# Gathering the tokens of the first two experts into two PSUM banks in turn

## Chip, cores, metric

One NeuronCore of a Trainium2 chip runs the whole program. The metric is the device time of one execution in microseconds (us), as the median of several runs.

## What is computed

A trunk of two layers over 256 tokens of width 1024, batch 1, all in float32. Layer 0 mixes with mLSTM and gated linear attention and has a dense SwiGLU; layer 1 mixes with retention and RWKV-7 and has eight SwiGLU experts, of which each token uses two. The change lies at the start of the experts:

```python
logits = (h @ router).astype(jnp.float32)
top_val, top_idx = lax.top_k(logits, TOP_K)            # TOP_K = 2 of N_EXPERTS = 8
top_w = jax.nn.softmax(top_val, axis=-1)
gate = jnp.sum(jax.nn.one_hot(top_idx, N_EXPERTS) * top_w[..., None], axis=-2)
for e in range(N_EXPERTS):                             # D_FF = 3584
    out = out + gate[..., e:e + 1] * swiglu(h, w_gate[e], w_up[e], w_down[e])
return rms_norm(x + out, final_norm_g)
```

## The kernel before

The program is a chain of blocks; in each block the engines run lists of their own and meet through semaphores. Float32 values that meet in the big products are split in two float32r parts, hi and lo, and each product is three matmuls (hi with hi, lo with hi, hi with lo; lines 2161 to 2163).

The last block, `moe` (line 2478), begins with the routing (`route_scalar`, `route_tensor`, `route_vector`). TensorE transposes the residual so that tokens lie on the partitions: PSUM banks 0 and 1 hold the first 128 tokens, banks 2 and 3 the other 128, each bank one half of the 1024 columns. VectorE scales them in place, ScalarE copies them to `rows_hi`, VectorE subtracts to `rows_lo`. `rest_of_rows(0)` (line 2099) does this for the left halves, which are banks 0 and 2, and brings the semaphore `rows_split` to 2; `rest_of_rows(1)` brings it to 4.

Each expert works on at most 128 tokens, picked by a product with a one-hot matrix, `hot_now`. Experts are gathered in pairs. One pair takes eight groups (`GATHERS`): group q makes two of the eight 128-row tiles of the tokens, from `rows_hi` if q is even and from `rows_lo` if it is odd. A group is four matmuls of 256 columns (line 2331) that fill one bank, and one ScalarE copy of that bank to `tok_hi` or `tok_lo` (`keep_tokens`, line 2189). All groups use bank 0, so group q waits until the copy of group q-1 is done (semaphore `tok_kept`, line 2326), and the copy waits for its group (`gathered`).

For the first pair of experts the list of TensorE is (lines 2397 to 2405): wait for `rows_split` 2, group 0, the seeding, then groups 1 to 7, with a wait for `rows_split` 4 ahead of group 4. The seeding (`seed`, line 2072) adds the residual to the output accumulators: eight float32 matmuls against the identity, which the trace shows as sixteen, into banks 4 and 5. It raises `seeded`, on which SyncE waits before it loads weight half 13 into the tile `res` (line 1963). Then the first expert starts; it waits for all eight copies (line 2346). Later pairs are gathered in between the pieces of the expert before them.

The expert weights stream through a ring of 14 slots of 1 MB (a "half"). Each half makes two pieces. For each piece ScalarE makes `w_hi` (line 2149) and VectorE `w_lo` (line 2155); four pieces can be ahead of TensorE. A piece is six matmuls of 512 columns. SyncE may refill a slot once VectorE is done with it. Before the first copy of tokens, ScalarE has in its list the exponentials of the routing (line 2041), a table load (line 2042) and the copies of weight pieces 2 and 3.

Down projections write banks 2 and 3, gate and up projections banks 0 and 1, the output accumulates in banks 4 to 7.

Of the kernel before, what the change touches and what calls it, by code (L numbers as in the profile page):

```python
# [26 lines left out]
P = 128  # L27
# [7 lines left out]
CAP = 128  # L35
# [1881 lines left out]
HALVES = 2 * len(ORDER)  # L1917
PIECES = 2 * HALVES
GATHERS = 8
PAIR = 2  # L1920


# [56 lines left out]
def token_pairs(part, q):  # L1979

    return part[:, 2 * q:2 * q + 2, :, :].rearrange("p k e t -> p (k e t)")
# [201 lines left out]
def pass_scalar(k, x, act, p):  # L2183

    x0, n0 = E * p, (E + 1) * p

    def keep_tokens(e, q):
        act.wait_ge(x.gathered, 4 * x0 + q + 1 + 4 * e)
        act.copy(token_pairs(x.tok_hi if q % 2 == 0 else x.tok_lo, q // 2), k.bank(0)).then_inc(x.tok_kept, 1)  # L2189

    def keep_output(e, d):
        act.wait_ge(x.piece_used, X_SPLIT + PIECES * x0 + PIECES * e)
        act.wait_ge(x.out_done, FREE + 2 * n0 + d + 2 * e)
        act.copy(x.y_hi[:, :], k.bank(2 + d)).then_inc(x.y_hi_done, 1)

    def around(j, e, gathers=False):

        if j in (X_SPLIT, 2 * X_SPLIT):
            keep_output(e, j // X_SPLIT - 1)
        for c in range(FC):  # L2200
            if j == last_piece("gate", c) + X_SPLIT:
                act.wait_ge(x.piece_used, X_SPLIT + PIECES * x0 + last_piece("gate", c) + 1 + PIECES * e)
                act.wait_ge(x.turned, FREE + FC * x0 + c + FC * e)
                act.activation(x.hid[:, :], k.bank(0), ACT.Silu).then_inc(x.gate_kept, 1)
            if j == turn_after(c) + X_SPLIT:
                act.wait_ge(x.turned, FREE + FC * x0 + c + 1 + FC * e)
                act.copy(x.hid_hi[:, c % 2, :], k.bank(1)).then_inc(x.hid_hi_done, 1)
        if j == TABLE_AFTER + X_SPLIT:
            act.wait_ge(x.hot_turned, x0 + 1 + e)
            act.wait_ge(x.out_done, FREE + 2 * n0 + 2 + 2 * e)  # L2210
            act.copy(x.scatter_now[:, :], k.bank(0)[:, 0:T]).then_inc(x.scatter_ready, 1)
        for q in range(GATHERS if gathers else 0):
            if j == GATHER_FROM + q + X_SPLIT:
                keep_tokens(e + 1, q)

    if p:
        for j in range(X_SPLIT):
            expert_hi(k, x, act, p, 0, j)
    else:
        act.sem_inc(x.gate_kept, FREE)  # L2220
    for q in range(GATHERS):
        keep_tokens(0, q)
    def pair(first):
        for i in range(PAIR):
            for j in range(X_SPLIT, PIECES + X_SPLIT):
                around(j, first + i, i == PAIR - 1)
                expert_hi(k, x, act, p, first + i, j)

    if p:
        with act.Fori(0, E - PAIR, PAIR) as first:  # L2230
            pair(first)
    else:
        for first in range(0, E - PAIR, PAIR):
            pair(first)
    for j in range(X_SPLIT, PIECES + X_SPLIT):
        around(j, E - PAIR)
        expert_hi(k, x, act, p, E - PAIR, j)
    for j in range(X_SPLIT, PIECES):
        around(j, E - 1)
        expert_hi(k, x, act, p, E - 1, j)  # L2240
# [76 lines left out]
def pass_tensor(k, x, pe, p):  # L2317

    x0, n0 = E * p, (E + 1) * p

    def gather(e, q):

        if q == 0:
            pe.wait_ge(x.hot_ready, x0 + PAIR + e)
        else:
            pe.wait_ge(x.tok_kept, 4 * x0 + q + 4 * e)
        src = x.rows_hi if q % 2 == 0 else x.rows_lo
        for i in range(2):
            kt = 2 * (q // 2) + i
            for a in range(TH):  # L2330
                ins = pe.matmul(k.bank(0)[:, i * PAIR * CAP:(i + 1) * PAIR * CAP], src[:, a, kt * P:(kt + 1) * P],  # L2331
                                x.hot_now[:, a, :, :].rearrange("p e t -> p (e t)"), start=a == 0, stop=a == 1)
        ins.then_inc(x.gathered, 1)

    def weigh(e, i):

        pe.wait_ge(x.hid_ready, FREE + FC * x0 + FC * e)
        pe.wait_ge(x.now_ready, x0 + PAIR - i + e)
        for a in range(TH):
            ins = pe.matmul(k.bank(1)[:, 0:1], x.hot_now[:, a, i, :].bitcast(F32), x.now[:, a, 1, i:i + 1], start=a == 0, stop=a == 1)  # L2340
        ins.then_inc(x.weighed, 1)

    def expert(e, i, gathers):

        if i == 0:
            pe.wait_ge(x.tok_kept, 4 * x0 + GATHERS + 4 * e)
        for j in range(PIECES):
            kind, c = ORDER[j // 4]
            if j == first_piece("up", 0):
                pe.wait_ge(x.weight_ready, x0 + 1 + e)  # L2350
            if j % 4 == 0 and kind == "down":
                pe.wait_ge(x.hid_ready, FREE + FC * x0 + c + 1 + FC * e)
                if c == 0:
                    pe.wait_ge(x.y_ready, 2 * n0 + 2 + 2 * e)
            elif j % 4 == 0 and (c or kind == "up"):
                pe.wait_ge(x.gate_kept if kind == "gate" else x.hid_ready, FREE + FC * x0 + c + FC * e)
            if j == first_piece("gate", 4):
                pe.wait_ge(x.scatter_ready, n0 + 2 + e)
            pe.wait_ge(k.lo_ready, PIECES * x0 + j + 1 + PIECES * e)
            hi, lo = x.w_hi[:, j % X_SPLIT, :], x.w_lo[:, j % X_SPLIT, :]  # L2360
            for n in range(2):
                cols = slice(n * CH, (n + 1) * CH)
                if kind == "down":
                    f = j % 4
                    hid = slice(f * CAP, (f + 1) * CAP)
                    ins = expert_three(pe, k.bank(2 + n), x.hid_hi[:, c % 2, hid], x.hid_lo[:, c % 2, hid], hi[:, cols], lo[:, cols],
                                       c == 0 and f == 0, c == FC - 1 and f == MF - 1)
                else:
                    kt = 2 * (j % 4) + n
                    ins = expert_three(pe, k.bank(0 if kind == "gate" else 1), x.tok_hi[:, kt, i, :], x.tok_lo[:, kt, i, :], hi[:, cols],  # L2370
                                       lo[:, cols], kt == 0, kt == KT - 1)
            ins.then_inc(x.piece_used, 1)
            for c in range(FC):
                if j == turn_after(c):
                    pe.wait_ge(x.multiplied, FREE + FC * x0 + c + 1 + FC * e)
                    for f in range(MF):
                        ins = pe.transpose(k.bank(1)[:, f * CAP:(f + 1) * CAP], x.hid[:, f * P:(f + 1) * P], k.c("ident"))  # L2377
                    ins.then_inc(x.turned, 1)
            if j in SCATTER_AFTER:
                d = SCATTER_AFTER.index(j)  # L2380
                pe.wait_ge(x.y_ready, 2 * n0 + d + 1 + 2 * e)
                pe.wait_ge(x.scatter_ready, n0 + 1 + e)
                scatter(k, x, pe, d).then_inc(x.out_done, 1)
            if j == TABLE_AFTER:
                pe.wait_ge(x.gate_kept, FREE + FC * x0 + 4 + FC * e)
                for a in range(TH):
                    ins = pe.transpose(k.bank(0)[:, a * CAP:(a + 1) * CAP], x.hot_now[:, a, i, :].bitcast(F32), k.c("ident"))  # L2387
                ins.then_inc(x.hot_turned, 1)
            for q in range(GATHERS if gathers else 0):
                if j == GATHER_FROM + q:  # L2390
                    if q == 0:
                        pe.wait_ge(x.gate_kept, FREE + FC * x0 + FC + FC * e)
                    gather(e + 1, q)
            if j == WEIGH_AFTER:
                weigh(e, i)

    if p == 0:
        pe.wait_ge(x.rows_split, 2)
        gather(0, 0)
        pe.wait_ge(x.places_kept, 1)  # L2400
        seed(k, x, pe, 0)
        for q in range(1, GATHERS):
            if q == GATHERS // 2:
                pe.wait_ge(x.rows_split, 4)
            gather(0, q)
    else:
        for q in range(GATHERS):
            gather(0, q)
    if p:
        with pe.Fori(0, E - PAIR, PAIR) as first:  # L2410
            for i in range(PAIR):
                expert(first + i, i, i == PAIR - 1)
    else:
        for e in range(E - PAIR):
            expert(e, e % PAIR, e % PAIR == PAIR - 1)
    for i in range(PAIR):
        expert(E - PAIR + i, i, False)
# [202 lines left out]
```

## Time and profile before

| | us |
|---|---|
| median of 3 runs (lowest, highest) | 1661.64 (1659.46, 1661.84) |
| profiled execution, own time | 1660.96 |
| its span, first to last instruction | 1659.2 |
| PE busy in the span | 1578.7 (95%) |
| VectorE busy | 1288.3 (78%) |
| ScalarE busy | 1060.6 (64%) |
| HBM read | 440.32 MB, 266 GB/s over the span |

PE is TensorE's matmuls and PEld its weight loads, DVE is VectorE, ACT is ScalarE, POOL is GpSimd, SP is SyncE; SPq is the queue that issues the transfers. An L with a number is a line of the kernel. A row of a timeline begins with its start and its length in us and ends, in brackets, with the idle time before it and what ended that. The granted clock of TensorE is given as a share of its full 2.4 GHz; 0.50 is 1.2 GHz. Each execution was taken from a run of its own, so the span and a sum made in it stand beside that run's time, 1660.96.

### The profile page before, as it was taken

Reading aid. Unit: us, or ns where it says so; the run is one execution under the profiler, and the core shown is the slowest. Engines: PE = TensorE matmul, PEld = TensorE weight load, DVE = VectorE, ACT = ScalarE, POOL = GpSimd, SP = SyncE. Lnnn points to the kernel's source line nnn. Section 1 sums busy time; section 2 is a strip of 40 time slices with the busy share of each in tenths; the row PEclk is TensorE's granted clock in tenths of the full one; section 3 lists DMA queues with packets and bytes.
Section 4 is the critical chain, followed back from the end, with each engine's and each line's share of the span. In section 5 each row is a group of like instructions: output and inputs, shape, how many; then the busy total and the mean of one; then the engine's idle time right before and its main releaser. Section 6 shows DMA issues by size and latency. Waiting matters only on the chain.

```text
span 1659.2 us, 25899 instructions
## 1 busy us (share of the span) xinstructions
PE 1578.7 (95%) x10456; PEld 1380.9 (83%) x10456; DVE 1288.3 (78%) x1395; ACT 1060.6 (64%) x1219; POOL 23.6 (1%) x32
## 2 busy tenths in 40 slices
PE   5989999999799978999999999999999999999997
PEld 4869999999699967788888888888888888888885
DVE  5976655554685454699898899998999898899996
ACT  3636544443643233687778777778777778787785
POOL 0000000000003000000000000000000000000000
PEclk9999999999899987899999999999999999999999
DMA  6424455454532107999999999999999999999970
GB/s 208 153 103 146 176 187 192 165 203 143 180 103 104 52 15 295 339 367 378 356 372 359 334 371 364 367 368 353 346 375 375 353 372 340 356 371 371 350 294 27
DMA packets 193079, 443.07 MB, mean 267 GB/s; under 512 B 10416, under 2 KB 11712, under 8 KB 192960
## 3 DMA queue, kind: packets, MB, share of 16 engines
q1 hardware_dynamic: 192960, 441.40, 73.9%
q8 instruction: 85, 1.39, 0.3%
q14 instruction: 34, 0.28, 0.0%
HBM read 440.32 MB, written 1.05 MB: 266 GB/s over the span
## 4 chain that ended last, share of the span: by engine, by line
PE 60%; ACT 1%; DVE 0%; issue 0%; DVEq 0%; ACTq 0%
PE ps L2161 19%; PE ps L2163 18%; PE ps L2162 18%; PE ps L2377 1%; PE ps L2331 1%; PE ps L2424 1%; PE ps L2059 0%; PE ps L2075 0%; PE ps L2340 0%; PE ps L2054 0%; ACT moe_tok_lo L2189 0%; ACT moe_tok_hi L2189 0%; PE ps L2464 0%; ACT moe_w_hi L2149 0%; PE ps L2387 0%
## 5 line engine op out<-in xcount | busy, mean ns | idle before, releaser
L2155 DVE TENSOR_TENSOR moe_w_lo<-ring_more,moe_w_hi 128x1024 fp32r<-128x1024 f32 x336 | 402.2, 1223 | 42.8 <-ACT moe_w_hi L2149 39.1
L2149 ACT CAST moe_w_hi<-ring_more 128x1024 fp32r<-128x1024 f32 x336 | 348.7, 1051 | 68.4 <-PE ps L2163 67.2
L2155 DVE TENSOR_TENSOR moe_w_lo<-ring,moe_w_hi 128x1024 fp32r<-128x1024 f32 x288 | 347.1, 1223 | 41.8 <-ACT moe_w_hi L2149 37.9
L2161 PE MATMUL ps<-moe_w_hi,moe_tok_hi 128*128 128x512 f32 x896 | 355.2, 396 | 0.7 <-ACT moe_tok_lo L2189 0.7
L2163 PE MATMUL ps<-moe_w_lo,moe_tok_hi 128*128 128x512 f32 x896 | 350.0, 391 | 0.0
L2162 PE MATMUL ps<-moe_w_hi,moe_tok_lo 128*128 128x512 f32 x896 | 349.4, 390 | 0.0
L2149 ACT CAST moe_w_hi<-ring 128x1024 fp32r<-128x1024 f32 x288 | 299.8, 1050 | 65.3 <-PE ps L2163 65.1
L365 ACT CAST ev_w_hi<-ring 128x1024 fp32r<-128x1024 f32 x120 | 125.2, 1047 | 163.4 <-PE ps L411 160.9
L370 DVE TENSOR_TENSOR ev_w_lo<-ring,ev_w_hi 128x1024 fp32r<-128x1024 f32 x120 | 146.5, 1223 | 106.4 <-ACT ev_w_hi L365 105.9
L2163 PEld LDWEIGHTS ps<-moe_w_lo,moe_tok_hi 128*128 128x128 f32 x896 | 168.6, 188 | 36.2
L2161 PEld LDWEIGHTS ps<-moe_w_hi,moe_tok_hi 128*128 128x128 f32 x896 | 168.8, 188 | 34.1 <-ACT moe_tok_lo L2189 1.0
L2162 PEld LDWEIGHTS ps<-moe_w_hi,moe_tok_lo 128*128 128x128 f32 x896 | 168.9, 188 | 33.5
L409 PE MATMUL ps<-ev_h_hi,ev_w_hi 128*128 128x256 f32 x640 | 184.0, 287 | 5.6 <-DVE ev_w_lo L370 5.1
L410 PE MATMUL ps<-ev_h_lo,ev_w_hi 128*128 128x256 f32 x640 | 182.4, 285 | 0.0
L411 PE MATMUL ps<-ev_h_hi,ev_w_lo 128*128 128x256 f32 x640 | 182.4, 285 | 0.0
L2161 PE MATMUL ps<-moe_w_hi,moe_hid_hi 128*128 128x512 f32 x448 | 175.9, 393 | 0.0
L2163 PE MATMUL ps<-moe_w_lo,moe_hid_hi 128*128 128x512 f32 x448 | 174.6, 390 | 0.0
L2162 PE MATMUL ps<-moe_w_hi,moe_hid_lo 128*128 128x512 f32 x448 | 174.6, 390 | 0.0
L409 PEld LDWEIGHTS ps<-ev_h_hi,ev_w_hi 128*128 128x128 f32 x640 | 122.8, 192 | 7.7 <-DVE ev_w_lo L370 5.9
L410 PEld LDWEIGHTS ps<-ev_h_lo,ev_w_hi 128*128 128x128 f32 x640 | 122.8, 192 | 0.1
L411 PEld LDWEIGHTS ps<-ev_h_hi,ev_w_lo 128*128 128x128 f32 x640 | 122.8, 192 | 0.0
L2163 PEld LDWEIGHTS ps<-moe_w_lo,moe_hid_hi 128*128 128x128 f32 x448 | 84.1, 188 | 18.0
(400 smaller groups left out, 2197.9 us busy)
## 6 DMA issues: line engine op xcount, KB each, us to landing
ring<-in_o_moe_w_gate_dram SPq DMA_DIRECT2D x64, 1024.0 KB, 6.9
ring_more<-in_o_moe_w_down_dram SPq DMA_DIRECT2D x64, 1024.0 KB, 6.5
ring_more<-in_o_moe_w_up_dram SPq DMA_DIRECT2D x56, 1024.0 KB, 6.1
ring<-in_o_moe_w_up_dram SPq DMA_DIRECT2D x48, 1024.0 KB, 6.7
ring_more<-in_o_moe_w_gate_dram SPq DMA_DIRECT2D x48, 1024.0 KB, 6.7
ring<-in_o_moe_w_down_dram SPq DMA_DIRECT2D x32, 1024.0 KB, 6.0
res<-in_o_moe_w_down_dram SPq DMA_DIRECT2D x16, 1024.0 KB, 6.7
ring<-in_e_w_in_dram SPq DMA_DIRECT2D x7, 2048.0 KB, 8.6
```

What stands on the lines that cost most here:

```text
L365: act.copy(part(self.w_hi), src).then_inc(self.hi_ready, 1)
L370: engine.tensor_tensor(part(self.w_lo), src, part(self.w_hi).bitcast(F32), ALU.subtract).then_inc(self.lo_ready, 1)
L409: pe.matmul(out, a_hi, b_hi, start=start, stop=False, skip_group_check=True)
L410: pe.matmul(out, a_hi, b_lo, start=False, stop=False, skip_group_check=True)
L411: return pe.matmul(out, a_lo, b_hi, start=False, stop=True, skip_group_check=True)
L2149: act.copy(x.w_hi[:, j % X_SPLIT, :], expert_slot(k, j // 2)[:, j % 2 * PIECE:(j % 2 + 1) * PIECE]).then_inc(x.hi_ready, 1)
L2155: dve.tensor_tensor(x.w_lo[:, j % X_SPLIT, :], expert_slot(k, j // 2)[:, j % 2 * PIECE:(j % 2 + 1) * PIECE], x.w_hi[:, j % X_SPLIT, :].bit ...
L2161: pe.matmul(out, x_hi, hi, start=start, stop=False)
L2162: pe.matmul(out, x_lo, hi, start=False, stop=False)
L2163: return pe.matmul(out, x_hi, lo, start=False, stop=stop)
L2331: ins = pe.matmul(k.bank(0)[:, i * PAIR * CAP:(i + 1) * PAIR * CAP], src[:, a, kt * P:(kt + 1) * P], x.hot_now[:, a, :, :].rearrange("p e ...
L2377: ins = pe.transpose(k.bank(1)[:, f * CAP:(f + 1) * CAP], x.hid[:, f * P:(f + 1) * P], k.c("ident"))
```

## The change

Group q of the first pair of experts goes to bank 0 if q is even and to bank 2 if it is odd. With two banks, group q waits for the copy of group q-2 instead of q-1; groups 0 and 1 wait for no copy. Group 1 comes ahead of the seeding in TensorE's list. The copy of group q reads the same bank. The groups of later pairs, and of the second pass that runs only if an expert has more than 128 tokens, keep bank 0 and their waits.

```diff
+FIRST_BANKS = (0, 2)
@@ pass_scalar
-    def keep_tokens(e, q):
+    def keep_tokens(e, q, bank=0):
         act.wait_ge(x.gathered, 4 * x0 + q + 1 + 4 * e)
-        act.copy(token_pairs(x.tok_hi if q % 2 == 0 else x.tok_lo, q // 2), k.bank(0)).then_inc(x.tok_kept, 1)
+        act.copy(token_pairs(x.tok_hi if q % 2 == 0 else x.tok_lo, q // 2), k.bank(bank)).then_inc(x.tok_kept, 1)
...
     for q in range(GATHERS):
-        keep_tokens(0, q)
+        keep_tokens(0, q, 0 if p else FIRST_BANKS[q % 2])
@@ pass_tensor
-    def gather(e, q):
-
-        if q == 0:
+    def gather(e, q, banks=(0,)):
+
+        if q < len(banks):
             pe.wait_ge(x.hot_ready, x0 + PAIR + e)
         else:
-            pe.wait_ge(x.tok_kept, 4 * x0 + q + 4 * e)
+            pe.wait_ge(x.tok_kept, 4 * x0 + q + 1 - len(banks) + 4 * e)
...
-                ins = pe.matmul(k.bank(0)[:, i * PAIR * CAP:(i + 1) * PAIR * CAP], src[:, a, kt * P:(kt + 1) * P],
+                ins = pe.matmul(k.bank(banks[q % len(banks)])[:, i * PAIR * CAP:(i + 1) * PAIR * CAP], src[:, a, kt * P:(kt + 1) * P],
...
     if p == 0:
         pe.wait_ge(x.rows_split, 2)
-        gather(0, 0)
+        gather(0, 0, FIRST_BANKS)
+        gather(0, 1, FIRST_BANKS)
         pe.wait_ge(x.places_kept, 1)
         seed(k, x, pe, 0)
-        for q in range(1, GATHERS):
+        for q in range(2, GATHERS):
             if q == GATHERS // 2:
                 pe.wait_ge(x.rows_split, 4)
-            gather(0, q)
+            gather(0, q, FIRST_BANKS)
```

## Rows read from the trace of the kernel before

**Rows 1.** The page, the span in 40 slices: PE busy tenths, granted clock.

```profile
PE   5989999999799978999999999999999999999997
PEclk9999999999899987899999999999999999999999
```

**Rows 2.** Windows: stretch, length, busy us (count) per engine, clock, DMA share, GB/s.

```profile
700.00:900.00 200.00, 200.00 (x911) 165.47 (x910) 184.02 (x170) 158.67 (x170) 0.90 (x1) 1.00 1.01 370
...
1600.00:1640.00 40.00, 40.00 (x184) 33.12 (x183) 37.11 (x36) 31.62 (x35) 0.00 (x0) 1.00 0.19 76
```

**Rows 3.** Waits of PE from 640 us on: total us, times, longest.

```profile
PE ps L2331 <- ACT moe_tok_hi L2189: 2.5, 4, 0.7
PE ps L2331 <- ACT moe_tok_lo L2189: 2.1, 3, 0.8
```

**Rows 4.** Timeline of PE around the first gathering, groups 0, 1, 3, 4, 5.

```profile
652.80 1.22 PE L2331 MATMUL ps<-moe_hot_now,moe_rows_hi 128*128 128x256 f32 x4 [2.86 <-DVE moe_rows_lo L2103]
653.82 3.33 PE L2075 MATMUL ps<-consts,res 128*128 128x128 f32 x16
657.65 0.74 PE L2331 MATMUL ps<-moe_hot_now,moe_rows_lo 128*128 128x256 f32 x4 [0.50 <-ACT moe_tok_hi L2189]
...
660.48 1.23 PE L2331 MATMUL ps<-moe_hot_now,moe_rows_lo 128*128 128x256 f32 x4 [0.68 <-ACT moe_tok_hi L2189]
662.48 1.19 PE L2331 MATMUL ps<-moe_hot_now,moe_rows_hi 128*128 128x256 f32 x4 [0.77 <-ACT moe_tok_lo L2189]
664.34 1.23 PE L2331 MATMUL ps<-moe_hot_now,moe_rows_lo 128*128 128x256 f32 x4 [0.68 <-ACT moe_tok_hi L2189]
...
670.04 0.80 PE L2161 MATMUL ps<-moe_w_hi,moe_tok_hi 128*128 128x512 f32 x1 [0.68 <-ACT moe_tok_lo L2189]
```

**Rows 5.** Timeline of ScalarE and VectorE in the same stretch.

```profile
653.13 1.28 DVE L2103 TENSOR_TENSOR moe_rows_lo<-ps,moe_rows_hi 128x512 fp32r<-128x512 f32 x2
...
655.12 1.99 ACT L2149 CAST moe_w_hi<-ring 128x1024 fp32r<-128x1024 f32 x2
...
657.02 0.58 ACT L2189 CAST moe_tok_hi<-ps 128x512 fp32r<-128x512 f32 x1
...
658.43 0.59 ACT L2189 CAST moe_tok_lo<-ps 128x512 fp32r<-128x512 f32 x1 [0.83 <-PE ps L2331]
...
669.41 0.59 ACT L2189 CAST moe_tok_lo<-ps 128x512 fp32r<-128x512 f32 x1 [1.31 <-PE ps L2331]
669.89 0.59 ACT L2194 CAST moe_y_hi<-ps 128x512 fp32r<-128x512 f32 x1
```

**Rows 6.** Timeline of PE: inside the first expert, and a group between two pieces.

```profile
674.63 0.50 PE L2340 MATMUL ps<-moe_now,moe_hot_now 128*128 128x1 f32 x4
...
678.76 0.39 PE L2161 MATMUL ps<-moe_w_hi,moe_tok_hi 128*128 128x512 f32 x1
...
680.12 0.39 PE L2161 MATMUL ps<-moe_w_hi,moe_tok_hi 128*128 128x512 f32 x1
...
900.90 0.64 PE L2331 MATMUL ps<-moe_hot_now,moe_rows_hi 128*128 128x256 f32 x4
...
901.37 0.40 PE L2161 MATMUL ps<-moe_w_hi,moe_hid_hi 128*128 128x512 f32 x1
```

**Rows 7.** Windows as in rows 2, of stretches at either level of the clock.

```profile
656.80:660.20 3.40, 1.83 (x11) 1.23 (x10) 2.84 (x6) 1.74 (x4) 1.10 (x1) 0.99 1.05 386
660.40:670.00 9.60, 6.09 (x20) 4.65 (x20) 0.00 (x0) 2.97 (x7) 0.00 (x0) 0.50 1.04 401
670.04:673.50 3.46, 3.46 (x8) 2.81 (x9) 0.69 (x1) 0.87 (x2) 0.00 (x0) 0.50 1.03 390
...
480.00:490.00 10.00, 7.85 (x176) 7.61 (x175) 9.37 (x16) 4.24 (x6) 0.00 (x0) 1.00 0.39 146
```

**Rows 8.** SyncE's queue: timeline around the seeding, and its longest wait.

```profile
655.14 2.55 SPq L1972 DMA_DIRECT2D ring_more<-in_o_moe_w_down_dram  x1
...
657.73 1.23 SPq L1972 DMA_DIRECT2D res<-in_o_moe_w_down_dram  x1
...
SPq L1972 <- DVE moe_w_lo L2155: 526.1, 222, 12.0
```

## The prediction

> **What bounds the kernel now.** I start with the span in slices: PE is at 9 tenths from about 680 us to the end, and before that there are two dips of PE and of its clock [rows 1]. The stage of the experts is then read in wide windows. From 700 to 900 us PE is busy for 200.00 of 200 us at granted clock 1.00, while VectorE has 8% to spare and ScalarE 21% [rows 2]. The waits of PE from 640 us on say where it is not busy: seven waits between token groups, 4.6 us in all [rows 3]; no wait on weights is among them. So from the first matmul of the first expert at 670.04 [rows 4] the end hangs on PE's own work, and whatever lets that matmul start earlier moves the end by as much, unless the weights run out.
>
> The timeline of PE from 652.80 to 670.04 is the change's place. Group 0 and the seeding run back to back; groups 1 to 7 then run as a strict turn of matmuls and copy [rows 4]. At full clock one turn takes (660.48 - 657.65) / 2 = 1.42 us: 0.74 for the matmuls, then about 0.04, then 0.59 for the copy, then about 0.05 [rows 4, 5]. At half clock a turn takes (670.04 - 662.48) / 4 = 1.89 us. The clock is the second thing to see. It is 0.99 from 656.8 to 660.2, where PE is busy for 1.83 of 3.4 us, and then 0.50 through the remaining groups and up to about 673.5, after 3.5 us of solid work on the expert [rows 7]. So the gaps of the turns are paid for twice: as gaps, and as a clock that has fallen when the expert starts.
>
> **The change part by part.**
>
> Group 1 ahead of the seeding. Its matmuls need the left halves of `rows_lo`, the same event that releases group 0 (the row of group 0 names it) [rows 4]. At half clock a group holds PE for 653.82 - 652.80 = 1.02 us [rows 4], so the seeding starts at about 654.84. Before, the seeding's matmuls ended at 657.15, the last ones at full clock. The clock should rise where it did, near 656.7; by then (656.7 - 654.84) / 0.21 = 9 of its 16 matmuls are issued (0.21 = 3.33 / 16, the row of the seeding), the other 7 take half of that each, 0.7 us, and the seeding ends near 657.5. Group 2 can't start before 657.65 anyway, since the first copy ends at 657.60: ScalarE is on weight pieces until 657.11 and reaches its first copy only at 657.02 [rows 5]. So moving the group costs nothing; its cover is ScalarE's queue, and if the clock rose later it would cost up to 0.5 us. SyncE's half 13 waits for the seeding. It was issued at 657.73, right behind half 12, which held the queue until 657.69 [rows 8]. A seeding that ends at 657.5 is still ahead of that; at the latest it is 0.5 us behind, while that half is for pieces 26 and 27 of the expert.
>
> Two banks. The pair of banks has a turn of 1.42 us each at full clock, shifted against one another, if neither PE nor ScalarE is full. PE: a group between two pieces holds it for 901.37 - 900.90 = 0.47 us at full clock [rows 6], twice that is 0.94. ScalarE: two copies in a row start 669.89 - 669.41 = 0.48 us apart [rows 5], twice that is 0.96. Both fit. Going through it: copy 0 from 657.02, copy 1 right behind it to 658.09. Group 2 from 657.65, group 3 from 658.14, which waits for copy 1 and for PE at once. Then groups 4 and 6 follow group 2 at 1.42 and 2.84 us (659.07, 660.49) and groups 5 and 7 follow group 3 (659.56, 660.98). Group 7 ends its matmuls at 661.72, its copy at 662.35, and the expert starts at 662.4. With PE held 0.58 rather than 0.47 us by a group that follows an idle gap, it would be 662.5. The waits for `rows_split` 4 (done by 654.41 [rows 5]) and for `places_kept` are long over. I take 662.45, that is 7.6 us earlier than 670.04.
>
> The clock. In the new stretch the record of PE should show groups of 0.74 us at starts 0.5 and 0.9 apart, so about 1.3 of each 1.42 us busy, where the turns before had 0.74 of 1.42. The clock fell behind a stretch with 1.83 of 3.4 us busy, and stayed at 1.00 through a stretch with 7.85 of 10 us busy [rows 7]. The new stretch is nearer to the second, and I take it that the clock stays at full level into the expert. Then pieces 0 and 1, which took 674.63 - 670.04 = 4.59 us [rows 4, 6], take 2 x 1.36 us (680.12 - 678.76, six matmuls at full clock [rows 6]) and 0.1 for the start, 2.83 us. That gives 1.75 us more. Bounds: 0 if the clock has fallen by then, 1.75 if it stays up.
>
> A rule speaks against this step. The Trainium skill, page "TensorE: Matmul & The Clock Gate", section "A second HAM failure mode: psum-queue depth-cycling", names a kernel that cycled through PSUM banks, in which PE idled briefly between its groups often enough that the clock went to and fro between its levels. By that rule the 1.75 us would be lost, and the sum would be that of rival 1. The row from 656.8 to 660.2, after which the clock fell, agrees with it for a single bank [rows 7]; no row shows it for two.
>
> The weights. PE takes 1 MB per two pieces, 370 GB/s in the stretch from 700 us; from 656.8 to 673.5 the transfers ran at 386 to 401 GB/s [rows 2, 7]. Afterwards SyncE waited for VectorE 222 times, which is a ring that is full, and from 1600 to 1640 only 76 GB/s moved, since the last weights were in long before PE needed them [rows 2, 8]. The expert starts 9.3 us earlier; that takes some three of the fourteen halves off the lead. So it stays PE that bounds.
>
> Sum: 7.6 + 1.75 = 9.35 us. Made against the profiled execution's own time this is 1660.96 - 9.35 = 1651.6 us. That execution stands 0.7 us under the median of the runs shown, from which it would be 1652.3. I take 1651.9.
>
> **The rivals.**
>
> (1) The clock falls, or never rises, all the same. For it: the clock did fall right here, and the new stretch still has short gaps. At half clock a pair of groups holds PE for 2 x 1.02 = 2.04 us, which is more than a turn of 1.89. Group 2 then starts behind a seeding at half clock, at 658.2, group 6 at 662.3, group 7 at 663.3, its matmuls end at 664.5, its copy at 665.2. The gain is 4.8 us, and the expert's start stays slow: 1656.1. Against it: at half clock PE would have no idle time in these turns, and it was just such solid work that brought the clock up, both at the seeding and at the expert. Parts of the stretch at the low level would give times between 1651.6 and 1656.1.
>
> (2) The banks don't overlap: something else serialises the groups (a copy that can't run beside the writes to another bank). Only group 1 is then gained, one turn of 1.42 to 1.89 us: 1659.3. Against it: copy and matmuls of different banks already run side by side in the routing and in each expert.
>
> (3) The transfers become the bound, so that the earlier start is waited for later. Then the end is set by the stream of weights, which nothing in the change moves forward: no change, 1661.0. For it: the DMA share is 1.01 from 700 to 900 [rows 2]. Against it: the waits of SyncE and the empty queue near the end.
>
> (4) Slower. The same stream bounds, and in addition the seeding ends up to 1.0 us later, with half 13 and everything in SyncE's queue behind it, and PE, waiting for weights now and then, loses its clock. One fall costs what the start of the expert shows, 1.75 us [rows 4, 6]; 1661.0 + 1.0 + 2 x 1.75 = 1665.5. It decides only if the supply is under PE's 370 GB/s; the 386 to 401 GB/s [rows 7] are above it.
>
> **How the numbers follow.** Forecast 83% (1651.9, by itself 1650.1 to 1653.9: the runs shown lie 1.5 us under and 0.9 us over the profiled one, and 0.5 to 1.4 us go to a stretch partly at half clock). Rival 1 8%, 1656.1 and what lies near it. Rival 2 3%, rival 3 3%, rival 4 3%. The range 1650.0 to 1655.5 holds the forecast and the partly slow cases and leaves out the full rival 1 and the others, under 2 in 10. A measurement of this kernel can tell about 0.2%, 3.3 us, from no change. Forecast and rival 1 are faster by more: 91%. Rivals 2 and 3 are within: 6%. Rival 4 is slower: 3%.
>
> **What would show each step.** In the timeline of the kernel after: group 1 starts about 1 us behind group 0, ahead of the seeding; group 2 starts at about 657.65, just behind the first copy; later groups come in pairs with 1.4 us from pair to pair, and each lasts 0.74 us, not 1.2. The granted clock is 1.00 from 657 us through the start of the expert, whose first matmul starts near 662.45. PE waits for copies about 1 us in all rather than 4.6 and 0.7, and never for `w_lo`. The window from 700 us on looks as before. The prediction is wrong if the clock is 0.50 between 660 and 666, if a wait of PE or ScalarE for weights shows up after 700, or if two copies in a row are more than 0.7 us apart.

## The result and the profile after

| | before | after |
|---|---|---|
| median of 5 runs (lowest, highest), us | 1659.57 (1656.34, 1661.84) | 1648.53 (1646.80, 1652.88) |
| profiled execution: own time, span | 1660.96, 1659.2 | 1652.88, 1651.1 |

The ratio is 0.9935, with a 95% interval of 0.9914 to 0.9956: faster, by 10.8 us at a level of 1659.57, and between 7.3 and 14.3. The time lies 1.5 us under the range, which began at 1650.0. The profiled execution of the changed kernel is the slowest of its five.

The timeline of PE in the changed kernel, its first fence, answers to [rows 4]; ScalarE's, in the second, to [rows 5]. The new lines are numbered one higher (2332 is the group, 2190 the copy, 2076 the seeding, 2162 the first matmul of a piece).

```profile
653.95 1.22 PE L2332 MATMUL ps<-moe_hot_now,moe_rows_hi 128*128 128x256 f32 x4 [2.86 <-DVE moe_rows_lo L2104]
654.97 1.05 PE L2332 MATMUL ps<-moe_hot_now,moe_rows_lo 128*128 128x256 f32 x4
655.82 2.87 PE L2076 MATMUL ps<-consts,res 128*128 128x128 f32 x16
658.79 0.75 PE L2332 MATMUL ps<-moe_hot_now,moe_rows_hi 128*128 128x256 f32 x4
659.37 0.64 PE L2332 MATMUL ps<-moe_hot_now,moe_rows_lo 128*128 128x256 f32 x4
660.30 0.71 PE L2332 MATMUL ps<-moe_hot_now,moe_rows_hi 128*128 128x256 f32 x4 [0.29 <-ACT moe_tok_hi L2190]
660.85 0.64 PE L2332 MATMUL ps<-moe_hot_now,moe_rows_lo 128*128 128x256 f32 x4
661.69 0.73 PE L2332 MATMUL ps<-moe_hot_now,moe_rows_hi 128*128 128x256 f32 x4 [0.20 <-ACT moe_tok_hi L2190]
662.26 0.66 PE L2332 MATMUL ps<-moe_hot_now,moe_rows_lo 128*128 128x256 f32 x4
663.59 0.50 PE L2162 MATMUL ps<-moe_w_hi,moe_tok_hi 128*128 128x512 f32 x1 [0.68 <-ACT moe_tok_lo L2190]
...
666.45 0.50 PE L2341 MATMUL ps<-moe_now,moe_hot_now 128*128 128x1 f32 x4
```

```profile
656.26 1.99 ACT L2150 CAST moe_w_hi<-ring 128x1024 fp32r<-128x1024 f32 x2
658.16 0.58 ACT L2190 CAST moe_tok_hi<-ps 128x512 fp32r<-128x512 f32 x1
658.64 0.59 ACT L2190 CAST moe_tok_lo<-ps 128x512 fp32r<-128x512 f32 x1
659.58 0.59 ACT L2190 CAST moe_tok_hi<-ps 128x512 fp32r<-128x512 f32 x1 [0.35 <-PE ps L2332]
```

All comparisons that follow are made from the start of group 0, since the two executions reach it at different times (652.80 and 653.95). Group 2 starts 4.84 us behind it; the first turn of the kernel before started at 4.85. The pairs of groups follow at 1.51 and 1.39 us, copies in a pair 0.48 apart. The expert starts 9.64 us behind group 0, where it took 17.24, and its first two pieces take 2.86 us instead of 4.59.

The windows of the changed kernel, with the columns of rows 2, show the clock at full level through the later groups and the start of the expert, where it was 0.50 before [rows 7]; from 700 us on PE is as full as before [rows 2]:

```profile
656.70:660.10 3.40, 3.21 (x21) 2.82 (x20) 3.30 (x8) 3.05 (x6) 1.10 (x1) 0.85 1.05 386
660.10:662.50 2.40, 2.00 (x14) 1.82 (x15) 0.75 (x1) 1.66 (x5) 0.00 (x0) 1.00 1.05 388
662.50:666.00 3.50, 2.83 (x15) 2.21 (x14) 0.69 (x1) 2.19 (x4) 0.00 (x0) 1.00 1.06 392
...
700.00:900.00 200.00, 200.00 (x918) 165.87 (x917) 182.95 (x168) 158.93 (x172) 0.90 (x1) 1.00 1.02 374
```

The waits of PE for copies of tokens, between the groups and ahead of the expert, have shrunk to these, against [rows 3]; from 640 us on no wait of PE is for weights:

```profile
PE ps L2162 <- ACT moe_tok_lo L2190: 0.7, 1, 0.7
PE ps L2332 <- ACT moe_tok_hi L2190: 0.5, 2, 0.3
```

So from group 0 to the end of the span the two traces differ by (1659.2 - 652.80) - (1651.1 - 653.95) = 9.25 us, and by 21.83 - 12.50 = 9.33 us up to the 128x1 matmuls behind piece 1. The forecast had 9.35. But the medians differ by 11.04, and the time of the changed kernel is under the range. The experiments look for the reason.

### The profile page after: what moved, and what is told of

Its sections match the earlier page's. It is cut to its first block, busy times and chain, and to the rows that moved or that the text cites. A ratio compares the mean times of both kernels' runs of the same rounds, so it can differ in the third digit from the quotient of the medians.

```text
span 1651.1 us, 25899 instructions
## 1 busy us (share of the span) xinstructions
PE 1573.8 (95%) x10456; PEld 1378.3 (83%) x10456; DVE 1288.1 (78%) x1395; ACT 1059.9 (64%) x1219; POOL 23.5 (1%) x32
## 3 DMA queue, kind: packets, MB, share of 16 engines
q8 instruction: 85, 1.39, 0.3%
## 4 chain that ended last, share of the span: by engine, by line
PE 60%; ACT 1%; DVE 0%; issue 0%; DVEq 0%; ACTq 0%
PE ps L2162 19%; PE ps L2164 19%; PE ps L2163 18%; PE ps L2378 1%; PE ps L2426 1%; PE ps L2332 1%; PE ps L2060 0%; PE ps L2076 0%; PE ps L2341 0%; PE ps L2055 0%; ACT moe_tok_hi L2190 0%; PE ps L2466 0%; ACT moe_w_hi L2150 0%; PE ps L2388 0%; DVE res L2455 0%
```

## The experiments

Each execution is cut in five: to the start of group 0; from there to the first expert's first matmul; its two first pieces, up to the 128x1 matmuls; on to ScalarE's first copy behind the last expert; and the rest of the span. Times in us, from the traces:

| kernel | to group 0 | groups, seeding | pieces 0, 1 | experts | rest | span |
|---|---|---|---|---|---|---|
| before | 652.80 | 17.24 | 4.59 | 970.74 | 13.8 | 1659.2 |
| r5, before again | 647.03 | 17.17 | 5.29 | 970.67 | 14.6 | 1654.8 |
| after | 653.95 | 9.64 | 2.86 | 970.75 | 13.9 | 1651.1 |
| r1, whole again | 653.83 | 9.65 | 2.87 | 970.75 | 13.7 | 1650.8 |
| r8, whole a third time | 647.14 | 10.27 | 2.86 | 970.49 | 13.9 | 1644.7 |
| r2, banks only | 652.79 | 9.76 | 2.87 | 970.74 | 13.6 | 1649.8 |
| r3, early group only | 653.51 | 14.82 | 5.28 | 971.20 | 15.3 | 1660.1 |
| r4, filled gaps | 646.85 | 15.20 | 2.86 | 970.49 | 12.1 | 1647.5 |
| r6, four banks | 646.85 | 9.37 | 2.88 | 970.49 | 13.9 | 1643.5 |
| r7, copies first | 653.62 | 7.37 | 2.84 | 970.51 | 14.6 | 1648.9 |
| r9, before, filled | 649.32 | 16.24 | 4.90 | 970.49 | 11.9 | 1652.9 |
| r10, whole, filled | 649.00 | 9.64 | 2.87 | 970.49 | 12.0 | 1644.0 |
| r11, copies first, filled | 650.72 | 7.21 | 2.84 | 970.49 | 12.9 | 1644.2 |

A trace without filled routing gaps is called early below if group 0 starts near 647 us, and late if it starts near 653.

### r1 and r8: the whole change again

No edit.

> The whole change once more, with more rounds. Theory: from the start of group 0 to the end of the span it takes 997 us in every profiled execution, where the kernel before took 1006 us (both times from the two traces), so the change is worth 9.3 us, and what lies beyond that in the difference of the medians, and the spread of several us among runs, arises ahead of group 0, in code that is the same in both. Then the ratio comes near 1 - 9.3/1660 = 0.9944. Rival: the change is worth the 11.0 us that the medians showed, because something behind group 0 goes better than the one profile shows; then the ratio is near 0.9934 and the stretch from group 0 to the end is under 996 us.

Measured: 1647.9 us (1646.24 to 1652.61, 6 runs), ratio 0.9931 (0.9914 to 0.9948).

> The whole change a third time, beside the kernel before, on the same chip. Theory: 12.5 us from group 0 to the first weight of expert 0, as in the two traces so far (12.50, 12.52), and a difference of the medians between 8 and 12 us that differs from the 9.3 us only by how the runs fall on the early part. Rival: a time further under the kernel before, over 11 us, in both middle and ends of the two sets of runs.

Measured: 1648.09 us (1645.09 to 1652.19, 6 runs), ratio 0.9946 (0.9930 to 0.9962). From group 0 to the 128x1 matmuls it took 12.52 and 13.13 us. In r1 that stretch repeats to 0.02 us; in r8 group 0 itself comes 6.7 us sooner. From group 0 to the end of the span it is 997.0 and 997.6 us, after 997.2 in the first trace of the change; the rival of r1, under 996, is not seen. The medians differ from those of before by 11.65 and 10.62 us, above the 9.3, and the intervals of both ratios take in 0.9944. The two could not decide; r9 and r10 do.

### r5: the kernel before again

No edit.

> The kernel before once more, for a second trace of it. Theory: the way from the start of group 0 to the first weight of expert 0 (the 128x1 matmuls behind piece 1) is 21.8 us as in the first trace, within 0.5 us, and the spread of the times, 1655 to 1662 us, lies in what stands ahead of group 0, which the traces so far put at 646.9 to 654.0 us, and in the last matmuls behind the experts. Rival: the way from group 0 on varies by 2 us or more by itself, because the clock falls at another place of the turns; then part of the spread of before is gone in the changed kernel, and its gain is more than the 9.3 us of the first pair of traces.

Measured: 1659.12 us (1655.89 to 1660.64, 11 runs), ratio 1.0002 (0.9993 to 1.0011). From group 0 to the 128x1 matmuls it takes 22.46 us, against 21.83: 0.63 apart, a little over the 0.5 expected, since here the clock stays down through all twelve matmuls of pieces 0 and 1. Group 0 comes at 647.03 instead of 652.80. Against r8, the early trace of the change, the stretch to the 128x1 matmuls differs by 22.46 - 13.13 = 9.33 us, as between the two late ones, but in other parts: 6.90 us up to the expert and 2.43 in its first two pieces.

Two executions of the whole change, the first one and r8, reach group 0 6.8 us apart. The timeline of PE in the changed kernel, execution of the first result:

```profile
636.23 2.69 PE L2055 MATMUL ps<-consts,res 128*128 128x128 f32 x16 [2.24 <-PEq L451]
638.71 6.83 PE L2060 MATMUL ps<-moe_router,res 128*128 128x8 f32 x32
645.39 3.76 PE L2076 MATMUL ps<-consts,res 128*128 128x128 f32 x16
```

The same in r8:

```profile
634.35 1.94 PE L2055 MATMUL ps<-consts,res 128*128 128x128 f32 x16 [2.24 <-PEq L451]
636.12 3.84 PE L2060 MATMUL ps<-moe_router,res 128*128 128x8 f32 x32
639.81 3.45 PE L2076 MATMUL ps<-consts,res 128*128 128x128 f32 x16
...
643.69 0.59 PE L2069 MATMUL ps<-moe_chosen,consts 128*128 128x8 f32 x4
647.14 1.22 PE L2332 MATMUL ps<-moe_hot_now,moe_rows_hi 128*128 128x256 f32 x4 [2.86 <-DVE moe_rows_lo L2104]
```

It is the same code, 2.24 us of idle time of PE ahead of it in both. Of the 6.8 us, 1.88 stand ahead of these rows (636.23 against 634.35), and 4.9 arise from there to group 0. In one execution the 32 router matmuls (line 2060) take 6.83 us, in the other 3.84: 3.0 us, the largest part. The windows of the two give the clock. First execution, then r8:

```profile
637.00:640.00 3.00, 3.00 (x18) 3.00 (x17) 0.00 (x0) 2.10 (x4) 0.00 (x0) 0.54 1.06 396
```

```profile
637.00:640.00 3.00, 3.00 (x26) 3.00 (x26) 1.42 (x3) 2.94 (x6) 0.00 (x0) 0.90 1.08 393
```

All ten traces without fillings ahead of group 0 divide in the same way: four reach the routing (line 2054 or 2055) at 634.05 to 634.35 us and keep the clock for the router matmuls, six reach it at 635.14 to 636.23 and lose it. What makes an execution arrive sooner lies ahead of this stretch and was not looked for.

### r2: two banks only

```diff
-        gather(0, 1, FIRST_BANKS)
         pe.wait_ge(x.places_kept, 1)
         seed(k, x, pe, 0)
-        for q in range(2, GATHERS):
+        for q in range(1, GATHERS):
```

> Two banks, but group 1 stays behind the seeding. Theory: the gain is the overlap of copy and matmuls in the pairs, and the early group 1 gives only what copy 1 would otherwise wait for it, 0.4 us: group 1 starts near 4.4 us behind group 0, its copy ends 0.4 us later than in the whole change, the first expert starts 10.0 to 10.1 us behind group 0 (9.64 with the whole change, 17.24 before), clock 1.00 there, gain 8.9 us. Rival: the early group carries a large part, by keeping PE solid around the seeding, so that without it the clock falls in the turns; then the expert starts 11.5 us or more behind group 0 and the gain is 4 to 6 us.

Measured: 1650.71 us (1645.24 to 1652.22, 6 runs), ratio 0.9939 (0.9919 to 0.9959). The expert starts 9.76 us behind group 0, clock at full level: 0.12 us later than with the whole change. Group 1 starts at 656.92, just behind the seeding and 0.7 us ahead of group 2, so its copy finds it nearly done. In this late trace the early group is worth 0.1 us, less than the 0.4 expected; the rest is the second bank.

### r3: the early group only

```diff
+            pe.wait_ge(x.tok_kept, q)
             gather(0, q, FIRST_BANKS)
```

> Group 1 ahead of the seeding, and the banks alternate, but each of the groups 2 to 7 waits for the copy of the group before it, as with one bank. Theory: one turn is gained less the 0.5 us of the second copy; the clock falls as before, since the turns have the same gaps; the expert starts 15.8 to 16.4 us behind group 0; gain 0.9 to 1.4 us. Rival (the early group carries a large part): the clock stays at 1.00, six turns of 1.42 us, expert 14.0 us behind group 0, gain 5 us.

Measured: 1658.56 us (1654.49 to 1661.91, 12 runs), ratio 0.9993 (0.9980 to 1.0006): no difference can be told from the times. The timeline of PE from group 2 on:

```profile
658.85 0.73 PE L2332 MATMUL ps<-moe_hot_now,moe_rows_hi 128*128 128x256 f32 x4 [0.51 <-ACT moe_tok_lo L2190]
660.26 0.74 PE L2332 MATMUL ps<-moe_hot_now,moe_rows_lo 128*128 128x256 f32 x4 [0.68 <-ACT moe_tok_hi L2190]
661.73 0.71 PE L2332 MATMUL ps<-moe_hot_now,moe_rows_hi 128*128 128x256 f32 x4 [0.72 <-issue]
663.11 0.74 PE L2332 MATMUL ps<-moe_hot_now,moe_rows_lo 128*128 128x256 f32 x4 [0.68 <-ACT moe_tok_hi L2190]
664.52 1.23 PE L2332 MATMUL ps<-moe_hot_now,moe_rows_hi 128*128 128x256 f32 x4 [0.68 <-ACT moe_tok_lo L2190]
666.43 1.23 PE L2332 MATMUL ps<-moe_hot_now,moe_rows_lo 128*128 128x256 f32 x4 [0.68 <-ACT moe_tok_hi L2190]
668.33 0.79 PE L2162 MATMUL ps<-moe_w_hi,moe_tok_hi 128*128 128x512 f32 x1 [0.68 <-ACT moe_tok_lo L2190]
```

The gaps of 0.68 us are back, four groups still run at full clock, and then it falls and stays low through both pieces. The expert starts 14.82 us behind group 0, sooner than the 15.8 expected, because the clock fell later in the turns; the pieces took 5.28 us, which takes part of that back. To the 128x1 matmuls it is 20.10 us, a gain of 1.7 on the first trace of before, where 0.9 to 1.4 were expected; the interval of the times, which reaches a gain of 3.3, has room for it.

### r4: the kernel before, its gaps filled

```diff
-        for q in range(1, GATHERS):
-            if q == GATHERS // 2:
-                pe.wait_ge(x.rows_split, 4)
+        pe.wait_ge(x.rows_split, 4)
+        for q in range(1, GATHERS):
             gather(0, q)
+            for i in range(4):
+                pe.matmul(k.bank(3)[:, 0:PAIR * CAP], x.rows_hi[:, 0, i * P:(i + 1) * P],
+                          x.hot_now[:, 0, :, :].rearrange("p e t -> p (e t)"), start=True, stop=True)
```

> The kernel before, one bank and group 1 behind the seeding, with four extra matmuls of 256 columns into bank 3 behind each of the groups 1 to 7; nobody reads their result. They fill the gap in which PE waits for the copy. Theory: the clock fell because of these gaps, so it now stays at 1.00; the turns take 1.42 us each, the expert starts 14.8 us behind group 0 instead of 17.24, its first two pieces take 2.9 us instead of 4.6; gain 4.2 us from the clock alone, with more work. Rival: the clock falls for another reason (the turn through the copy, or where it stands in time); then the filled turns are at half clock, 1.9 us or more each, and the kernel is the same or up to 2 us slower.

Measured: 1650.01 us (1649.13 to 1655.96, 8 runs), ratio 0.9957 (0.9941 to 0.9974). Line 2406 is the filling:

```profile
655.02 0.73 PE L2331 MATMUL ps<-moe_hot_now,moe_rows_lo 128*128 128x256 f32 x4 [0.20 <-ACT moe_tok_hi L2189]
655.59 0.64 PE L2406 MATMUL ps<-moe_hot_now,moe_rows_hi 128*128 128x256 f32 x4
656.43 0.73 PE L2331 MATMUL ps<-moe_hot_now,moe_rows_hi 128*128 128x256 f32 x4 [0.20 <-ACT moe_tok_lo L2189]
...
662.05 0.50 PE L2161 MATMUL ps<-moe_w_hi,moe_tok_hi 128*128 128x512 f32 x1 [0.20 <-ACT moe_tok_lo L2189]
```

The turns are still 1.41 us, one bank, one copy at a time, and PE does 28 matmuls more; but from the first of the turns shown the clock stays at full level, and the pieces take 2.86 us. From group 0 to the 128x1 matmuls it is 18.06 us: 3.8 us less than in the first trace of before and 4.4 less than in r5, the one whose group 0 comes as early. So the clock fell because of the gaps, and it alone is worth some 4 us: 1.7 to 2.4 in the pieces, 2.0 in the groups. The ratio of the times says more, 7.1 us (4.3 to 9.8); its interval takes in the 4 us, and the traces of this stretch show nothing above them.

### r6 and r7: what bounds the stretch now

r6 uses banks 0, 2, 1, 3 in turn:

```diff
-FIRST_BANKS = (0, 2)
+FIRST_BANKS = (0, 2, 1, 3)
...
-        keep_tokens(0, q, 0 if p else FIRST_BANKS[q % 2])
+        keep_tokens(0, q, 0 if p else FIRST_BANKS[q % 4])
...
+        pe.wait_ge(x.rows_split, 4)
         for q in range(2, GATHERS):
-            if q == GATHERS // 2:
-                pe.wait_ge(x.rows_split, 4)
             gather(0, q, FIRST_BANKS)
```

> The whole change with four banks in turn (0, 2, 1, 3): groups 2 and 3 come right behind the seeding and wait for no copy; group q waits for the copy of group q-4. Theory: with two banks neither PE nor ScalarE is full, a pair takes 1.42 us; with four banks the copies follow one another at 0.48 us, so the eighth ends near 4.2 + 8 x 0.48 = 8.0 to 8.4 us behind group 0, and the expert starts there, 1.1 to 1.6 us earlier than with two banks; gain in all 10.4 to 10.9 us in the traces. Rival: the end of the stretch is set by PE (groups and seeding), and two banks already reach it: no difference from the whole change.

Measured: 1645.7 us (1645.25 to 1650.25, 5 runs), ratio 0.9936 (0.9921 to 0.9951). The expert starts 9.37 us behind group 0, against 10.27 in r8, which reaches group 0 as early: 0.9 us, under the 1.1 to 1.6 expected. To the 128x1 matmuls it is 12.25 us, 10.2 less than in r5. PE has no gap left between the groups, but groups 2 to 7 stand behind the seeding and start only 5.15 us behind group 0, since it ran at half clock; the six take PE 3.5 us, and the last copy 0.6 more.

r7 adds two things to r6, which were not tried apart: the seeding comes behind all eight groups, and ScalarE's other work behind its copies of tokens:

```diff
@@ route_scalar, moved to pass_scalar behind the eight copies
-    act.preload_act_table_set(SILU)
-    for j in range(2, X_SPLIT):
-        expert_hi(k, x, act, 0, 0, j)
@@ pass_tensor
-        pe.wait_ge(x.places_kept, 1)
-        seed(k, x, pe, 0)
         pe.wait_ge(x.rows_split, 4)
         for q in range(2, GATHERS):
             gather(0, q, FIRST_BANKS)
+        pe.wait_ge(x.places_kept, 1)
+        seed(k, x, pe, 0)
```

> Four banks, all eight groups ahead of the seeding, and ScalarE's table load and its copies of weight pieces 2 and 3 behind the eight copies of tokens instead of ahead of them. Theory: what held the first copy was ScalarE's queue (3.3 us of table load and two copies), and behind that PE's own work of eight groups and the seeding, 7.6 us, is the bound; the copies end under the seeding, the expert starts 7.6 to 8.0 us behind group 0; gain 11.3 to 11.7 us in the traces. Rival: the pieces 2 and 3 come late, since their copies and VectorE's subtractions now end 3 us later, and PE waits for them in the first expert; then the gain is no more than with four banks alone.

Measured: 1646.71 us (1643.03 to 1650.64, 6 runs), ratio 0.9927 (0.9911 to 0.9943). PE runs eight groups, the seeding and the expert without a wait, and the expert starts 7.37 us behind group 0:

```profile
658.80 0.64 PE L2333 MATMUL ps<-moe_hot_now,moe_rows_lo 128*128 128x256 f32 x4
659.28 1.95 PE L2073 MATMUL ps<-consts,res 128*128 128x128 f32 x16
660.99 0.48 PE L2159 MATMUL ps<-moe_w_hi,moe_tok_hi 128*128 128x512 f32 x1
```

That is a little under the 7.6 expected. To the 128x1 matmuls it is 10.21 us, 11.6 less than before, within what was expected, and no piece came late. The traces put r7 2.0 us ahead of r6 in this stretch; the medians, 1646.71 and 1645.7, do not show it, with ranges that overlap almost wholly.

### r9, r10, r11: the routing's gaps filled

The same edit on three kernels, the one before, the whole change, and r7:

```diff
@@ out_project, behind the odd layer's last product
+            for i in range(12 if name == "odd_out" else 0):
+                pe.matmul(k.bank(2)[:, 0:T], x.x_hi[:, i % 8, 0:P], x.x_hi[:, i % 8, :], start=True, stop=True)
@@ pass_tensor
     if p == 0:
+        for i in range(5):
+            pe.matmul(k.bank(4)[:, 0:P], k.c("ones"), k.c("ident"), start=True, stop=True)
         pe.wait_ge(x.rows_split, 2)
```

> The kernel before with matmuls that nobody reads in two idle gaps of PE ahead of group 0: twelve of 256 columns behind the last product of the odd output projection, and five float32 ones ahead of the wait for rows_split 2. Theory: the traces so far fall into two kinds, group 0 at 646.9 to 647.1 us or at 652.8 to 654.0 us, and the difference is the clock across the routing: the 32 router matmuls take 3.8 us in one kind and 6.8 us in the other. With the first gap filled the clock stays up across them in every run, group 0 starts by 647.5, and the times lie together near 1655 us instead of between 1654.6 and 1662.1. Rival: the two kinds come from somewhere else (earlier stages), so that the spread stays and the fillers cost up to 1 us.

> The whole change with the same matmuls in the two gaps. Theory: as in the run with the kernel before, the times lie together, now near 1645.5 us; the difference to that run is the change freed of the early part, 9.3 us as from group 0 on in the traces (21.8 and 22.5 us before, 12.5, 12.5 and 13.1 us with it). Rival: the change is worth the 10 to 11 us of the medians by itself; then the difference of these two runs is 10.5 us or more.

> Four banks and copies of tokens first, as in r7_copies_first, with the same matmuls in the gaps. Theory: 10.2 us from group 0 to the first weight of expert 0 or less, since more of it runs at full clock, and times near 1643 us. Rival: PE is held by the extra matmuls where it has less idle time, and it is no faster than r7_copies_first, 1646.7 us.

Measured:

| | median (lowest, highest), runs | ratio to before (interval) |
|---|---|---|
| r9, before, filled | 1654.64 (1653.01, 1657.05), 12 | 0.9975 (0.9966 to 0.9985) |
| r10, whole change, filled | 1645.54 (1645.05, 1646.98), 6 | 0.9924 (0.9911 to 0.9938) |
| r11, copies first, filled | 1644.63 (1643.04, 1645.98), 5 | 0.9915 (0.9900 to 0.9930) |

The timeline of PE in r10; line 466 is the first filling, 2402 the second:

```profile
632.35 1.60 PE L466 MATMUL ps<-odd_out_h_hi 128*128 128x256 f32 x12
634.75 1.94 PE L2057 MATMUL ps<-consts,res 128*128 128x128 f32 x16 [0.80 <-PEq L451]
636.53 4.06 PE L2062 MATMUL ps<-moe_router,res 128*128 128x8 f32 x32
...
645.99 2.48 PE L2402 MATMUL ps<-consts 128*128 128x128 f32 x10
649.00 1.22 PE L2334 MATMUL ps<-moe_hot_now,moe_rows_hi 128*128 128x256 f32 x4 [0.52 <-DVE moe_rows_lo L2106]
```

The first gap costs nothing to fill: from the start of the block's last product to the routing it is 2.52 us in r10 and in r8 alike. The router matmuls take 4.06 us (4.36 in r9, 4.35 in r11), in r11 too, which reaches the routing at 636.18 us, as late as the traces that lost the clock. The times draw together, to 4.0 us from lowest to highest in r9, 1.9 in r10 and 2.9 in r11, where sets of the kernel before spread over 4.8 to 7.1 and of the whole change over 6.1 to 7.1. The expectation missed one thing: group 0 comes at 649.0 to 650.7 and not by 647.5. The clock falls behind the router matmuls, as it does in r8 (0.53 from 640 to 643 us), but there it is 0.90 from 643 to 647, while in r9 and r10 it is 0.50 all the way to group 0, through the second filling. So the second filling did not keep the clock, and which of the two made the times draw together was not tried apart.

The two medians, r9 and r10, differ by 9.10 us, and the means by 9.0 with a standard error of 0.5. That is the change with much of the early spread taken out of both kernels; the rival of 10.5 us and more is ruled out. The traces of the pair differ by 21.14 - 12.51 = 8.6 us from group 0 to the 128x1 matmuls. r11 takes 10.05 us there, as expected. Its median is the lowest of the study, 2.1 us under r7, but over the 1643 expected, and only 0.9 under r10, with ranges that overlap.

## Why the prediction was wrong

**What bounds.** Right. The stretch of the experts takes 970.49 to 970.75 us in the traces of before and of the change alike, and PE never waits for weights in it, so what was gained ahead of it came through whole.

**Group 1 ahead of the seeding.** Said to cost nothing, or up to 0.5 us if the clock rose later. In the late traces it costs nothing: group 2 started 4.84 us behind group 0, as forecast. In r8 the seeding ran at half clock to its end, and group 2 started 5.15 us behind. Its gain, which the sum held within the start of the expert, is 0.1 us (r2).

**Two banks.** The expert's start was forecast 9.65 us behind group 0 (662.45 - 652.80) and came at 9.64 and 9.65 in the two traces that reach group 0 late, 10.27 in the one that reaches it early. The term of 7.6 us was measured as 7.60 in the late pair and as 6.90 in the early one (r5, r8).

**The clock.** Forecast 1.75 us, measured 4.59 - 2.86 = 1.73 in the late pair and 5.29 - 2.86 = 2.43 in the early one. That both pairs come to 9.33 us in all, with terms that differ by 0.7 each way, is luck as far as is known. The clock stayed at full level through the turns of two banks. The windows from 660.1 to 666 are at 1.00, with gaps of 0.29 and 0.20 us between the pairs of groups. The Trainium skill ("TensorE: Matmul & The Clock Gate", section "A second HAM failure mode: psum-queue depth-cycling") tells of a kernel that cycled through PSUM banks and whose clock went to and fro, because PE idled briefly between its groups. The alternation of two banks did not bring that about here. The idle gaps did: with one bank they were 0.68 us in each turn and the clock fell, and r4, with one bank and the gaps filled, kept it. Rival 1 is out. r4 shows also that the clock's share of the whole is larger than the 1.75 booked for it, some 4 us, since part of the 7.6 is groups that no longer run at half clock.

**The level and the range: this is the step that failed.** Under "How the numbers follow" the forecast's own range came from "the runs shown lie 1.5 us under and 0.9 us over the profiled one". Three runs had been shown, 1659.46 to 1661.84, and they were taken for the whole spread and, with their median of 1661.64, for a reason to move the forecast up from 1651.6 to 1651.9. The kernel before has times from 1654.6 to 1662.1 us in 69 runs, r5 among them, with a median of 1659.13, and its two traces are of the two kinds: group 0 at 647.03 or at 652.80 us, the clock across the routing being the larger part of the difference. That lies in code that the change doesn't touch. Under the median of the 69 runs the same 9.35 us gives 1649.8, which is outside the range already; the measured 1648.53 is 1.3 under that. The sum, 9.35 us, was put under the late kind, 1660.96, which gave 1651.6. The changed kernel's execution of that kind took 1652.88, and its group 0 came 1.15 us later than in the trace of before; without that it is 1651.7. The other kind, which r5 and r8 show as spans of 1654.8 and 1644.7, was not in the range at all: 9.3 us under 1654.6 is 1645.3, which is close to the lowest time that the change showed, 1645.09. A range for runs of both kinds, worked out from the 69 runs less 9.3, is about 1645 to 1653. A hint was in the rows: the slices of before from 581 to 705 us show the clock at 0.8, 0.7 and 0.8 [rows 1], and the part of them ahead of group 0 was taken as fixed.

The forecast of the difference was sound: 9.35 us against 9.33 (both pairs of traces), 9.10 (medians of r9 and r10) and 11.04 (first medians, interval 7.3 to 14.3). What the first medians had above it is within what five runs of such a spread allow. Over all runs the means are 1658.7 (69 runs) and 1648.7 (17 runs), 10.0 us apart, with a standard error of 0.7. Whether what is left over 9.3 is more than chance stays open.

Rivals 2 to 4 are out: the banks overlap, no transfer was waited for, and half 13, issued at 658.91 behind a half 12 that held the queue to 658.87, moved with nothing behind it late.

## What to carry to other kernels

Where an engine and its reader take turns on one PSUM bank, price the second bank twice: the overlap, and the clock that TensorE keeps because its gaps are gone; here the two were told apart by filling the gaps with matmuls that nobody reads (r4). Before giving a range, look at how the profiled execution stands among the runs and which stage ahead of the change has a clock that could as well have stayed up, and carry that spread into the range. Filling two gaps of the routing (r9) gained 4.1 us (2.5 to 5.6) by itself and made the times steadier, which also makes small changes measurable.

## What was not expected of the hardware

The same routing code ran in two ways: 32 matmuls of 8 columns in 3.8 or 6.8 us, with the same idle gap of 2.24 us ahead. The way from the first row of the routing to group 0 took 12.8 us in the early traces and 17.6 to 17.7 in the late ones. The last stage varies too: from ScalarE's first copy behind the experts to the end of the span it takes 11.9 to 15.3 us in the traces. Part of it is a pause of PE between matmuls of line 2466 that the chain of the changed kernel books as issue:

```profile
1638.74 1.62 PE ps L2466 x6
1640.37 1.71 issue
1642.08 0.52 PE ps L2466
```

In r4 the eight matmuls of this line run through without it, in 2.08 us at full clock; in r8 there is no pause either, but they take 3.84 us at half clock. What makes pause and clock come and go was not tried.
